# The opening of a two-block transformer kernel: another order of loads, splits and transposes

## The chip, the cores and the metric

The kernel runs on one core of one Trainium2 chip. The metric is the device time of one execution in microseconds; three runs of the kernel before are given, and their median stands for it. TensorE (PE) multiplies, VectorE (DVE), ScalarE (ACT) and GpSimd (POOL) work beside it, and SyncE (SP) issues most of the transfers. Times in the trace count from the first instruction of the profiled execution.

## The reference, cut to what matters

Two transformer blocks run one after the other on 256 rows of 1024 columns. All that the change touches is the first step of the first block: a norm of x and the product of the normed rows with w_in.

```python
u = rms_norm(h, g_mix[i])          # h = x, (1, 256, 1024) float32
z = u @ w_in[i]                    # w_in: 1024 x 4360 float32
q_a, k_a, v_a, q_b, k_b, v_b, f_b, gate_logits = jnp.split(z, SPLIT_POINTS, axis=-1)
```

Sliding-window attention, forgetting attention, gates, two further products and a gated embedding follow, then the second block with a modulation, two more branches and a gated feed-forward part. Everything is float32.

## The kernel before, in words

**Three products for one.** To keep float32's precision, each operand is split into an upper half (`w_hi`, `xT_hi`, written by ACT as a copy in the type float32r) and a lower half (`w_lo`, `xT_lo`, written by DVE as the difference to the original). PE then adds upper by upper, upper by lower and lower by upper into one PSUM bank: `mm3`, L1708.

**Units.** All weights come as a stream of units of 512 KB: two contraction tiles of 128 rows and up to 512 columns (slots `raw`, eight of them; split slots `w_hi`, `w_lo`, four). SP loads a unit, ACT writes its upper half, DVE its lower half, PE multiplies. In the first block a unit takes 12 products of 512 columns: two contraction tiles, two tiles of 128 rows, three products. The counters `hi_done`, `lo_done` and `units_used` say how many units each engine is through with. Every engine works through its own written list in order, so the order of the statements of an engine's block is the order of its work.

**x.** x arrives in four quarters of 256 columns (`load_x`, L420), each as two loads of 128 rows, one for each tile of rows. PE transposes a quarter, 128 by 128 at a time, into a PSUM bank (four transposes, L1853). ACT reads the bank and writes `xT_hi` times the norm's gain (L639 for the two tiles of the first quarter, L589 in `wide_hi` for the others, two instructions a quarter); DVE writes `xT_lo` from the same bank (L1135, L1048). The gain has to stand as columns, which is one small transpose of its own (L1897) and a copy by ACT (L635). The division by the root of the mean square comes later, when the products leave PSUM.

**The opening, by engine.** SP (L424 to L433): x's first quarter, the first unit in two loads of one contraction tile each (signals `first_in` and the slot's own), x's second quarter, unit 1 in one load, third quarter, unit 2, fourth quarter, units 3 to 7, then small vectors and tables. ACT (L632 to L660): issues the identity's and the gain's loads, copies the gain's columns, then `xT_hi` of tile 0, `w_hi` of unit 0's first tile, `xT_hi` of tile 1, `w_hi` of its second tile, then x's second quarter, unit 1, third quarter, units 2 and 3, fourth quarter, unit 4, the squares for the norm between further units. DVE (L1126 to L1156) follows with the lower halves in the same order. POOL (L491 to L501) writes four paddings with zeros and then issues two small loads, the sinks and the forget gate's bias, each spread over all 128 partitions; it then waits for the mean squares and takes the root. PE (L1893 to L1957) multiplies ones by ones six times, transposes the gain and x's first quarter, multiplies ones twice more, and goes on as follows:

```python
# unit 0, for each of its two contraction tiles: upper x upper, lower x upper, upper x lower
            if kk == 0:
                pe.wait_ge(sem("x_q1"), 32)
                transposes((3,), lambda t, k: h[:, t, (2 + k) * P:(3 + k) * P], "wt_done")
# behind unit 0 and behind unit 1
        if u < 2:
            pe.wait_ge(sem(("x_q2", "x_q3")[u]), 32)
            transposes((4 + u,), lambda t, k: h[:, t, (4 + 2 * u + k) * P:(5 + 2 * u + k) * P], "wt_done")
```

Unit u, for u of 1 to 3, starts with a wait for ACT's upper halves of x's quarter u (`wt_hi`, L1907). Units 2 and 3 are multiplied by `unit_pair_lows_last` (L1729): four products of upper by upper as soon as ACT has the unit's upper half, then the eight others in two groups of four, with a wait for DVE's halves ahead of each. From unit 4 on `unit_pair` (L1714) does all twelve behind one wait.

Of the kernel before, what the change touches and what calls it, by code (L numbers as in the profile page):

```python
# [7 lines left out]
P = 128  # L8
# [8 lines left out]
TILES = SEQ // P  # L17
# [42 lines left out]
def constants():  # L60
# [34 lines left out]
    "second_hi": "ACT: upper half of the second unit's first contraction tile", "second_lo": "DVE: its lower half",  # L95
# [76 lines left out]
def build(nc, x, p, g_mix, w_in, b_forget, swa_sinks, w_br_swa, w_br_fox, w_mix_out, g_mlp, w_ff1, w_ff2,  # L172
# [87 lines left out]
    with ExitStack() as ctx:  # L260
# [151 lines left out]
        def _(sp):  # L412
# [15 lines left out]
            load(1)  # L428
# [47 lines left out]
        def _(pool):  # L476
# [81 lines left out]
        def _(act):  # L558
# [91 lines left out]
            for kk, upper_half in enumerate((sem("second_hi"), hi_done)):  # L650
                nc.scalar.activation(w_hi[:, 1, kk, :], raw[:, st.slot[1], kk, :], ACT.Copy).then_inc(upper_half, 1)
# [365 lines left out]
        def _(dve):  # L1017
# [107 lines left out]

            nc.vector.memset(one_row[:, :], 0.0).then_inc(sem("zeros"), 1)  # L1126
# [3 lines left out]
            nc.vector.memset(ones, 1.0).then_inc(sem("ones"), 1)  # L1130
            dve.wait_ge(sem("vec_done"), 1)
            for kk, (x_upper, x_lower, upper_half, lower_half) in enumerate(((sem("x_hi"), sem("x_lo"), sem("first_hi"), sem("first_lo")),
                                                                             (sem("wt_hi"), sem("wt_lo"), hi_done, lo_done))):
# [3 lines left out]
                dve.wait_ge(upper_half, 1)  # L1137
                nc.vector.tensor_tensor(w_lo[:, 0, kk, :], raw[:, 0, kk, :], w_hi[:, 0, kk, :].bitcast(F32),
                                        ALU.subtract).then_inc(lower_half, 1)
            wt[0] = 1  # L1140
            done[0] = 1
            wide_lo((3,), xT_hi, xT_lo, 2, V_GMIX)
            for kk, (upper_half, lower_half) in enumerate(((sem("second_hi"), sem("second_lo")), (hi_done, lo_done))):
                dve.wait_ge(upper_half, 1 + kk)
                nc.vector.tensor_tensor(w_lo[:, 1, kk, :], raw[:, st.slot[1], kk, :], w_hi[:, 1, kk, :].bitcast(F32),
                                        ALU.subtract).then_inc(lower_half, 1)
# [30 lines left out]
            dve.wait_ge(sem("sinks_in"), 16)  # L1177
            nc.vector.tensor_scalar(nsink, sink, -1.0, None, ALU.mult).then_inc(sem("nsink"), 1)
            dve.wait_ge(sem("nsink"), 1)

            dve.wait_ge(sem("consts_in"), 16)
            for k in range(4):
# [6 lines left out]
                elif k == 2:  # L1189
                    dve.wait_ge(sem("pads_zero"), 3)  # L1190
                    qk_columns(1, (2, 4), kb_pad[:, :, 0, :], 0, (16 + AHEAD, 18 + AHEAD))
                    copy_T_halves(1, ka_pad, (6,), 2, 1)
            dve.wait_ge(sem("forget_in"), 16)
# [513 lines left out]
        def _(pe):  # L1707
# [20 lines left out]

            def unit_pair_lows_last(u, xh, xl, kt0, banks, last):  # L1729
# [157 lines left out]

            def ones_products(n):
# [9 lines left out]
            pe.wait_ge(sem("x_q0"), 32)  # L1898
            for bank, k, name in ((2, 0, "x_T"), (6, 1, "wt_done")):
                transposes((bank,), lambda t, kk: h[:, t, k * P:(k + 1) * P], name, 1)  # L1900
            ones_products(2)
            for c in range(5):
                banks = (2 * (c % 2), 2 * (c % 2) + 1)
                for kp in range(4):
# [12 lines left out]
                    if u == 1:  # L1917
                        for kk, (upper_half, lower_half) in enumerate(((sem("second_hi"), sem("second_lo")), (hi_done, lo_done))):
                            pe.wait_ge(upper_half, 1 + kk)
                            for t in range(TILES):  # L1920
                                nc.tensor.matmul(B[:, banks[t], :], xT_hi[:, 2 + kk, rows_of(t)], w_hi[:, 1, kk, :], start=False, stop=False)
                            if kk == 0:
                                pe.wait_ge(sem("wt_lo"), 2)
                            for t in range(TILES):
                                nc.tensor.matmul(B[:, banks[t], :], xT_lo[:, 2 + kk, rows_of(t)], w_hi[:, 1, kk, :], start=False, stop=False)
                            pe.wait_ge(lower_half, 1 + kk)
                            for t in range(TILES):
                                m = nc.tensor.matmul(B[:, banks[t], :], xT_hi[:, 2 + kk, rows_of(t)], w_lo[:, 1, kk, :], start=False, stop=False)
                        m.then_inc(units_used, 1)
# [8 lines left out]
                    else:  # L1938
                        for kk, (x_upper, upper_half, x_lower, lower_half) in enumerate((
                                (sem("x_hi"), sem("first_hi"), sem("x_lo"), sem("first_lo")), (sem("wt_hi"), hi_done, sem("wt_lo"), lo_done))):  # L1940
                            pe.wait_ge(x_upper, 1)
                            pe.wait_ge(upper_half, 1)
                            for t in range(TILES):
                                nc.tensor.matmul(B[:, banks[t], :], xT_hi[:, kk, rows_of(t)], w_hi[:, 0, kk, :], start=kk == 0, stop=False)
                            pe.wait_ge(x_lower, 1)
                            for t in range(TILES):
                                nc.tensor.matmul(B[:, banks[t], :], xT_lo[:, kk, rows_of(t)], w_hi[:, 0, kk, :], start=False, stop=False)
                            pe.wait_ge(lower_half, 1)
                            for t in range(TILES):
                                m = nc.tensor.matmul(B[:, banks[t], :], xT_hi[:, kk, rows_of(t)], w_lo[:, 0, kk, :], start=False, stop=False)  # L1950
                            if kk == 0:
                                pe.wait_ge(sem("x_q1"), 32)
# [393 lines left out]
```

## Time and profile before

| | us |
|---|---|
| runs of the kernel before | 824.09, 823.8, 824.1; median 824.09 |
| span of the profiled execution, first to last instruction | 822.3 |
| what lies around it, against the median | 1.8 |
| PE busy / DVE busy / ACT busy / POOL busy | 813.2 / 629.2 / 462.9 / 61.8 |

The profiled execution's own time outside the profiler is not given; its span is set beside the median of the three runs. PE's busy time counts a product from its start to its modelled end, so neighbouring products overlap; where the pace matters, the starts of neighbouring rows are read. A row of a timeline gives start, duration, engine, line, operation, output and inputs, shape and count, and in brackets the idle time of the engine ahead of it and what ended it. PEld is the load of the stationary operand, which runs ahead of its product.

### The profile page before, as it was taken

The page shows a single profiled execution, that of the slowest core. Times are in us where ns is not written, and L with a number is a line of the kernel's source. Part 1 is how long each engine was busy: PE and PEld are TensorE (multiplying, and loading weights), DVE is VectorE, ACT ScalarE, POOL GpSimd, SP SyncE. Part 2 cuts the span into 40 slices and gives each one's busy share as a digit, 9 for nine tenths or more (in the row PEclk, how much of TensorE's full clock was granted, in tenths as well). Part 3 has the DMA queues.
Part 4 walks back from the last instruction along what each step waited for, and adds up shares of the span by engine and source line. Part 5 has one row for each costly group of instructions (what it writes and reads, how often), then busy time and mean ns, then how long its engine had stood idle before and what let it go on. Part 6 is the DMA issues. An engine that isn't in the chain of part 4 may idle for free.

```text
span 822.3 us, 12294 instructions
## 1 busy us (share of the span) xinstructions
PE 813.2 (99%) x4272; PEld 677.6 (82%) x4272; DVE 629.2 (77%) x965; ACT 462.9 (56%) x751; POOL 61.8 (8%) x89
## 2 busy tenths in 40 slices
PE   9999999999999999999999999999999999999996
PEld 7897777898888888877978877888888888888885
DVE  5567777687888898878878997456796877677776
ACT  6657765466555555568644456446346554455444
POOL 3000000110011110301410000010000000000000
PEclk9999999999999999999999999999999999999999
DMA  9867445779999998543965574554544666655641
GB/s 290 285 195 241 134 126 186 241 278 406 341 343 324 332 331 331 190 122 104 264 221 143 166 218 136 171 154 153 180 155 127 199 188 208 202 175 171 210 129 52
DMA packets 89212, 173.15 MB, mean 211 GB/s; under 512 B 6552, under 2 KB 37000, under 8 KB 89040
## 3 DMA queue, kind: packets, MB, share of 16 engines
q1 hardware_dynamic: 83008, 142.56, 53.7%
q0 software_dynamic: 6000, 29.93, 10.4%
q8 instruction: 27, 0.44, 0.2%
q14 instruction: 17, 0.14, 0.1%
q10 hardware_dynamic: 160, 0.07, 0.0%
HBM read 170.42 MB, written 1.06 MB: 209 GB/s over the span
## 4 chain that ended last, share of the span: by engine, by line
PE 98%; issue 0%; DVE 0%; ACT 0%; POOLq 0%; POOL 0%; ACTq 0%; DVEq 0%
PE B L1710 20%; PE B L1712 20%; PE B L1711 20%; PE B L1773 15%; PE B L1776 8%; PE B L1853 2%; PE B L1788 2%; PE B L1883 2%; PE B L1861 1%; PE B L1874 1%; PE B L2127 1%; PE B L1791 1%; PE B L1819 0%; PE B L1810 0%; PE B L1821 0%; PE B L1760 0%
## 5 line engine op out<-in xcount | busy, mean ns | idle before, releaser
L1032 DVE TENSOR_TENSOR w_lo<-raw,w_hi 128x1024 fp32r<-128x1024 f32 (+3 forms) x154 | 184.8, 1209 | 49.4 <-ACT w_hi L569 48.0
L1710 PE MATMUL B<-w_hi,xT 128*128 128x512 f32 (+3 forms) x536 | 209.5, 391 | 0.0
L569 ACT ACTIVATE w_hi<-raw 128x1024 fp32r<-128x1024 f32 (+3 forms) x154 | 157.4, 1030 | 88.7 <-PE B L1712 74.4
L1712 PE MATMUL B<-w_hi,xT 128*128 128x512 f32 (+3 forms) x536 | 204.5, 381 | 0.0
L1711 PE MATMUL B<-w_lo,xT 128*128 128x512 f32 (+3 forms) x536 | 204.2, 381 | 0.0
L1710 PEld LDWEIGHTS B<-w_hi,xT 128*128 128x128 f32 x536 | 100.7, 188 | 20.7 <-issue 2.4
L1712 PEld LDWEIGHTS B<-w_hi,xT 128*128 128x128 f32 x536 | 100.7, 188 | 19.7
L1711 PEld LDWEIGHTS B<-w_lo,xT 128*128 128x128 f32 x536 | 100.9, 188 | 17.4
L1773 PE MATMUL B<-xT,w_hi 128*128 128x512 f32 x320 | 100.5, 395 | 0.0
L982 ACT ACTIVATE w_hi<-raw 128x1024 fp32r<-128x1024 f32 x60 | 62.2, 1055 | 42.5 <-PE B L1776 30.9
L1303 DVE TENSOR_TENSOR w_lo<-raw,w_hi 128x1024 fp32r<-128x1024 f32 x56 | 67.2, 1220 | 21.7 <-ACT w_hi L787 20.8
L1710 PE MATMUL B<-w_hi,sT 128*128 128x512 f32 (+1 forms) x201 | 78.9, 393 | 0.0
L1639 DVE TENSOR_TENSOR w_lo<-raw,w_hi 128x1024 fp32r<-128x1024 f32 x60 | 72.4, 1220 | 7.7 <-ACT w_hi L982 7.6
L1711 PE MATMUL B<-w_lo,sT 128*128 128x512 f32 (+1 forms) x201 | 77.9, 388 | 0.0
L1712 PE MATMUL B<-w_hi,sT 128*128 128x512 f32 (+1 forms) x201 | 77.8, 387 | 0.0
L787 ACT ACTIVATE w_hi<-raw 128x1024 fp32r<-128x1024 f32 x56 | 57.5, 1053 | 35.0 <-PE B L1776 30.6
L1776 PEld LDWEIGHTS B<-xT,w_lo 128*128 128x128 f32 x320 | 60.1, 188 | 14.1
L1773 PE MATMUL B<-sT,w_hi 128*128 128x512 f32 x224 | 70.3, 395 | 0.0
L1776 PE MATMUL B<-xT,w_lo 128*128 128x256 f32 x320 | 62.9, 278 | 0.0
L1311 DVE SCALAR_TENSOR_TENSOR Z<-Z,small 128x1536 f32<-128x1536 f32 x28 | 50.7, 1811 | 0.0
L1776 PEld LDWEIGHTS B<-sT,w_lo 128*128 128x128 f32 x224 | 42.1, 188 | 9.9
L1773 PEld LDWEIGHTS B<-xT,w_hi 128*128 128x128 f32 x320 | 49.4, 189 | 0.9 <-DVE Z L1625 0.2
(270 smaller groups left out, 1071.1 us busy)
## 6 DMA issues: line engine op xcount, KB each, us to landing
raw<-in_w_in_dram SPq DMA_DIRECT2D x79, 512.0 KB, 3.9
raw<-in_w_ff_dram SPq DMA_DIRECT2D x64, 512.0 KB, 7.6
Z<-in_w_ada_dram POOLq DMA_DIRECT2D x32, 768.0 KB, 7.6
raw<-in_w_ffn_gate_dram SPq DMA_DIRECT2D x44, 256.0 KB, 3.3
raw<-in_w_ffn_up_dram SPq DMA_DIRECT2D x44, 256.0 KB, 3.9
raw<-in_w_ffn_down_dram SPq DMA_DIRECT2D x20, 512.0 KB, 4.3
raw<-in_w_mix_out_dram SPq DMA_DIRECT2D x8, 512.0 KB, 3.7
raw<-in_w_ple_gate_dram SPq DMA_DIRECT2D x8, 512.0 KB, 4.3
```

Of the source, the lines that this page charges most:

```text
L569: nc.scalar.activation(w_hi[:, u % SPLIT, :, 0:n], raw[:, st.slot[u], :, 0:n], ACT.Copy).then_inc(hi_done, 1)
L787: nc.scalar.activation(w_hi[:, u % SPLIT, :, :], raw[:, st.slot[u], :, :], ACT.Copy).then_inc(hi_done, 1)
L982: nc.scalar.activation(w_hi[:, u % SPLIT, :, :], raw[:, st.slot[u], :, :], ACT.Copy).then_inc(hi_done, 1)
L1032: nc.vector.tensor_tensor(w_lo[:, u % SPLIT, :, 0:n], raw[:, st.slot[u], :, 0:n], w_hi[:, u % SPLIT, :, 0:n].bitcast(F32), ALU.subtract).t ...
L1303: nc.vector.tensor_tensor(w_lo[:, u % SPLIT, :, :], raw[:, st.slot[u], :, :], w_hi[:, u % SPLIT, :, :].bitcast(F32), ALU.subtract).then_in ...
L1311: nc.vector.scalar_tensor_tensor(ada_acc[:, 1536 * q:1536 * (q + 1)], ada_raw[:, q, :], silu_now, ada_acc[:, 1536 * q:1536 * (q + 1)], ALU ...
L1639: nc.vector.tensor_tensor(w_lo[:, u % SPLIT, :, :], raw[:, st.slot[u], :, :], w_hi[:, u % SPLIT, :, :].bitcast(F32), ALU.subtract).then_in ...
L1710: nc.tensor.matmul(bank, xh, wh, start=start, stop=False)
L1711: nc.tensor.matmul(bank, xh, wl, start=False, stop=False)
L1712: return nc.tensor.matmul(bank, xl, wh, start=False, stop=stop)
L1773: nc.tensor.matmul(B[:, i, :], w_hi[:, s, kk, cols], x2[:, kt0 + kk, :, :].rearrange("p e n -> p (e n)"), start=first and kk == 0, stop=False)
L1776: m = nc.tensor.matmul(B[:, i, SEQ:2 * SEQ], w_lo[:, s, kk, cols], x2[:, kt0 + kk, 0, :], start=False, stop=last and kk == 1)
```

## The change

1. **SP.** A quarter of x comes in one load of both tiles of rows instead of two. Unit 1 comes in two loads of one contraction tile each (`second_in` and the slot's signal) instead of one.
2. **ACT.** The upper half of unit 0's first tile is written first of all, ahead of the copy of the gain's columns and of `xT_hi`. ACT no longer writes the upper half of unit 1's first tile.
3. **DVE.** The ones are written first. The lower half of unit 0's first tile comes ahead of x's lower halves; both tiles of x then come ahead of the unit's second lower half. DVE writes both halves of unit 1's first tile itself, ahead of x's second quarter. The negated sinks move some 25 us back.
4. **PE.** One product of ones instead of two ahead of unit 0. The transposes of x's second quarter stand ahead of the last two products of unit 0, those of the third quarter behind six of unit 1's twelve products, those of the fourth behind the first four of unit 2. Units 0 and 1 are multiplied in another order.
5. **POOL.** The two small loads are issued behind the root of the first norm.

```diff
@@ SP
-                for t in range(TILES):
-                    sp.dma_start(h[:, t, c0:c0 + n], x[0, t * P:(t + 1) * P, c0:c0 + n]).then_inc(sem(name), 16)
+                sp.dma_start(h[:, :, c0:c0 + n], x[0].rearrange("(t p) n -> p t n", p=P)[:, :, c0:c0 + n]).then_inc(sem(name), 16)
...
-            load(1)
+            for kk, name in enumerate((sem("second_in"), landed[1])):
+                sp.dma_start(raw[:, st.slot[1], kk, :], w_in1[(2 + kk) * P:(3 + kk) * P, 0:512]).then_inc(name, 16)
@@ POOL
+            pool.wait_ge(sem("neg_half"), 1)
+            root(0)
             pool.dma_start(sink, ...
             pool.dma_start(bf, ...
-            pool.wait_ge(sem("neg_half"), 1)
-            root(0)
@@ ACT
+            act.wait_ge(sem("first_in"), 16)
+            nc.scalar.activation(w_hi[:, 0, 0, :], raw[:, 0, 0, :], ACT.Copy).then_inc(sem("first_hi"), 1)
             act.wait_ge(sem("vec_T"), 1)
             nc.scalar.activation(vec[:, 0:8], B[:, 7, 0:8], ACT.Copy).then_inc(sem("vec_done"), 1)
...
-                if kk == 0:
-                    act.wait_ge(sem("first_in"), 16)
-                    nc.scalar.activation(w_hi[:, 0, 0, :], raw[:, 0, 0, :], ACT.Copy).then_inc(sem("first_hi"), 1)
...
             wide_hi((3,), xT_hi, 2, V_GMIX)
             act.wait_ge(landed[1], st.landed[1])
-            for kk, upper_half in enumerate((sem("second_hi"), hi_done)):
-                nc.scalar.activation(w_hi[:, 1, kk, :], raw[:, st.slot[1], kk, :], ACT.Copy).then_inc(upper_half, 1)
+            nc.scalar.activation(w_hi[:, 1, 1, :], raw[:, st.slot[1], 1, :], ACT.Copy).then_inc(hi_done, 1)
             done[0] = 2
             wide_hi((4,), xT_hi, 4, V_GMIX)
             split_to(3)
@@ DVE
+            nc.vector.memset(ones, 1.0).then_inc(sem("ones"), 1)
...
+            opening_lo(0, 0, sem("first_hi"), 1, sem("first_lo"))
             dve.wait_ge(sem("vec_done"), 1)
...
+            opening_lo(0, 1, hi_done, 1, lo_done)
+            dve.wait_ge(sem("second_in"), 16)
+            nc.vector.tensor_copy(w_hi[:, 1, 0, :], raw[:, st.slot[1], 0, :]).then_inc(sem("second_hi"), 1)
+            opening_lo(1, 0, sem("second_hi"), 1, sem("second_lo"))
             wide_lo((3,), xT_hi, xT_lo, 2, V_GMIX)
...
+            opening_lo(1, 1, hi_done, 2, lo_done)
@@ PE
+            def opening_transposes(name, bank, k0):
+
+                pe.wait_ge(sem(name), 16)
+                transposes((bank,), lambda t, k: h[:, t, (k0 + k) * P:(k0 + k + 1) * P], "wt_done")
...
+                if u == 2:
+                    opening_transposes("x_q3", 5, 6)
...
-            ones_products(2)
+            ones_products(1)
...
+                        pe.wait_ge(sem("second_hi"), 1)
+                        products(banks, xT_hi, 2, w_hi, 1, 0)
+                        pe.wait_ge(sem("second_lo"), 1)
+                        products(banks, xT_hi, 2, w_lo, 1, 0)
+                        pe.wait_ge(hi_done, 2)
+                        products(banks, xT_hi, 3, w_hi, 1, 1)
+                        opening_transposes("x_q2", 4, 4)
+                        pe.wait_ge(sem("wt_lo"), 2)
+                        products(banks, xT_lo, 2, w_hi, 1, 0)
+                        products(banks, xT_lo, 3, w_hi, 1, 1)
+                        pe.wait_ge(lo_done, 2)
+                        products(banks, xT_hi, 3, w_lo, 1, 1).then_inc(units_used, 1)
...
+                        pe.wait_ge(sem("x_hi"), 1)
+                        pe.wait_ge(sem("first_hi"), 1)
+                        products(banks, xT_hi, 0, w_hi, 0, 0, True)
+                        pe.wait_ge(sem("first_lo"), 1)
+                        products(banks, xT_hi, 0, w_lo, 0, 0)
+                        pe.wait_ge(sem("x_lo"), 1)
+                        products(banks, xT_lo, 0, w_hi, 0, 0)
+                        pe.wait_ge(sem("wt_hi"), 1)
+                        pe.wait_ge(hi_done, 1)
+                        products(banks, xT_hi, 1, w_hi, 0, 1)
+                        pe.wait_ge(sem("wt_lo"), 1)
+                        products(banks, xT_lo, 1, w_hi, 0, 1)
+                        opening_transposes("x_q1", 3, 2)
+                        pe.wait_ge(lo_done, 1)
+                        products(banks, xT_hi, 1, w_lo, 0, 1).then_inc(units_used, 1)
```

`products` is a pair of products, one for each tile of rows, of one contraction tile.

## Rows read from the trace of the kernel before

**Rows 1.** The page's part 4: the chain that ended last, by engine.

```profile
PE 98%; issue 0%; DVE 0%; ACT 0%; POOLq 0%; POOL 0%; ACTq 0%; DVEq 0%
```

**Rows 2.** Timeline of PE, 0 to 25 us: start, duration, instruction.

```profile
4.30 0.27 PE L1897 MATMUL B<-cst,vrows 8*128 8x8 f32 x1
4.54 1.12 PE L1853 MATMUL B<-cst,h 128*128 128x128 f32 x4
...
6.47 0.75 PE L1944 MATMUL B<-w_hi,xT 128*128 128x512 f32 x2
7.06 0.63 PE L1947 MATMUL B<-w_hi,xT 128*128 128x512 f32 x2
...
8.04 0.66 PE L1853 MATMUL B<-cst,h 128*128 128x128 f32 x4
8.46 0.70 PE L1944 MATMUL B<-w_hi,xT 128*128 128x512 f32 x2
9.00 0.63 PE L1947 MATMUL B<-w_hi,xT 128*128 128x512 f32 x2
...
10.08 0.65 PE L1853 MATMUL B<-cst,h 128*128 128x128 f32 x4
...
13.34 0.60 PE L1853 MATMUL B<-cst,h 128*128 128x128 f32 x4
13.70 1.18 PE L1735 MATMUL B<-w_hi,xT 128*128 128x512 f32 x4
14.71 1.08 PE L1744 MATMUL B<-w_hi,xT 128*128 128x512 f32 x4
...
19.27 0.39 PE L1710 MATMUL B<-w_hi,xT 128*128 128x512 f32 x1
```

**Rows 3.** The chain in order of time, 0 to 45 us: start, length, line.

```profile
5.66 0.85 PE B L1891 x2
...
7.22 0.47 PE B L1947 x2
```

**Rows 4.** Timeline of ACT, 0 to 20 us.

```profile
4.61 0.18 ACT L635 ACTIVATE vec<-B 128x8 f32<-128x8 f32 x1 [1.38 <-PE B L1897]
5.33 0.47 ACT L639 ACTIVATE xT<-B,vec 128x256 fp32r<-128x256 f32 x1 [0.55 <-PE B L1853]
5.71 0.62 ACT L643 ACTIVATE w_hi<-raw 128x512 fp32r<-128x512 f32 x1
...
8.74 0.84 ACT L589 ACTIVATE xT<-B,vec 128x256 fp32r<-128x256 f32 x2 [1.53 <-PE B L1853]
...
12.24 1.06 ACT L569 ACTIVATE w_hi<-raw 128x1024 fp32r<-128x1024 f32 x1 [0.63 <-DMA raw<-in_w_in_dram]
...
15.35 0.82 ACT L589 ACTIVATE xT<-B,vec 128x256 fp32r<-128x256 f32 x2
16.06 1.05 ACT L569 ACTIVATE w_hi<-raw 128x1024 fp32r<-128x1024 f32 x1
```

**Rows 5.** Timeline of DVE, 5 to 10 us.

```profile
6.36 0.69 DVE L1138 TENSOR_TENSOR w_lo<-raw,w_hi 128x512 fp32r<-128x512 f32 x1
...
9.61 0.87 DVE L1048 SCALAR_TENSOR_TENSOR xT<-B,vec,xT 128x256 fp32r<-128x256 f32 x2 [1.56 <-ACT xT L589]
```

**Rows 6.** Timeline of SP's queue, 0 to 3 us.

```profile
0.89 0.87 SPq L422 DMA_DIRECT2D h<-in_x_dram  x2
1.81 0.90 SPq L426 DMA_DIRECT2D raw<-in_w_in_dram  x2
```

**Rows 7.** Transfers issued from 1.75 to 2.2 us: KB each, median us to landing.

```profile
raw<-in_w_in_dram SPq DMA_DIRECT2D x1, 256.0 KB, 3.4
```

**Rows 8.** Windows: busy time of each engine, PEclk, DMA share, GB/s.

```profile
10.00:11.00 1.00, 1.00 (x7) 0.88 (x7) 1.00 (x3) 0.84 (x3) 0.00 (x0) 1.00 0.87 120
```

**Rows 9.** Transfer queues, 9 to 11.5 us: packets, MB, share of 16 engines.

```profile
q0 software_dynamic: 49, 0.01, 30.5%
```

**Rows 10.** Waits of ACT, 15 to 60 us: total, times, longest.

```profile
ACT w_hi L569 <- DMA raw<-in_w_in_dram: 1.1, 1, 1.1
```

More of the change, by code:

```diff
@@ L94 @@
     "ident_in": "identity", "first_in": "first contraction tile of the first unit", "first_hi": "ACT: its upper half", "first_lo": "DVE: its lower half", "consts_in": "the other constants", "x_q0": "x, first quarter of the columns", "x_q1": "x, second quarter", "x_q2": "x, third quarter of its columns", "x_q3": "x, the last",
-    "second_hi": "ACT: upper half of the second unit's first contraction tile", "second_lo": "DVE: its lower half",
+    "second_in": "first contraction tile of the second unit", "second_hi": "DVE: upper half of the second unit's first contraction tile", "second_lo": "DVE: its lower half",
     "x_T": "PE: x's first contraction tile transposed", "x_hi": "ACT: upper half of x's first contraction tile", "x_lo": "DVE: its lower half",
@@ L1129, in _, with opening_lo @@
             nc.vector.memset(halves[:, :], 0.5)
-            nc.vector.memset(ones, 1.0).then_inc(sem("ones"), 1)
+            def opening_lo(slot, kk, upper_half, count, lower_half):
+                dve.wait_ge(upper_half, count)
+                nc.vector.tensor_tensor(w_lo[:, slot, kk, :], raw[:, st.slot[slot], kk, :], w_hi[:, slot, kk, :].bitcast(F32),
+                                        ALU.subtract).then_inc(lower_half, 1)
+            opening_lo(0, 0, sem("first_hi"), 1, sem("first_lo"))
             dve.wait_ge(sem("vec_done"), 1)
-            for kk, (x_upper, x_lower, upper_half, lower_half) in enumerate(((sem("x_hi"), sem("x_lo"), sem("first_hi"), sem("first_lo")),
-                                                                             (sem("wt_hi"), sem("wt_lo"), hi_done, lo_done))):
+            for kk, (x_upper, x_lower) in enumerate(((sem("x_hi"), sem("x_lo")), (sem("wt_hi"), sem("wt_lo")))):
                 dve.wait_ge(x_upper, 1)
@@ L1136, in _ @@
                                                xT_hi[:, kk, :].bitcast(F32), ALU.mult, ALU.subtract).then_inc(x_lower, 1)
-                dve.wait_ge(upper_half, 1)
-                nc.vector.tensor_tensor(w_lo[:, 0, kk, :], raw[:, 0, kk, :], w_hi[:, 0, kk, :].bitcast(F32),
-                                        ALU.subtract).then_inc(lower_half, 1)
             wt[0] = 1
-            done[0] = 1
+            opening_lo(0, 1, hi_done, 1, lo_done)
+            dve.wait_ge(sem("second_in"), 16)
+            nc.vector.tensor_copy(w_hi[:, 1, 0, :], raw[:, st.slot[1], 0, :]).then_inc(sem("second_hi"), 1)
+            opening_lo(1, 0, sem("second_hi"), 1, sem("second_lo"))
             wide_lo((3,), xT_hi, xT_lo, 2, V_GMIX)
[L1143 to L1146, printed above, removed]
+            opening_lo(1, 1, hi_done, 2, lo_done)
             done[0] = 2
@@ L1192, in _ @@
                     copy_T_halves(1, ka_pad, (6,), 2, 1)
+            dve.wait_ge(sem("sinks_in"), 16)
+            nc.vector.tensor_scalar(nsink, sink, -1.0, None, ALU.mult).then_inc(sem("nsink"), 1)
+            dve.wait_ge(sem("nsink"), 1)
             dve.wait_ge(sem("forget_in"), 16)
@@ L1885, in pair_scores, with products @@
                 m.then_inc(sem(name), 2)
+            def products(banks, rows, k, w, slot, kk, first=False):
+                for t in range(TILES):
+                    m = nc.tensor.matmul(B[:, banks[t], :], rows[:, k, rows_of(t)], w[:, slot, kk, :], start=first, stop=False)
+                return m
             def ones_products(n):
@@ L1917, in _ @@
                     if u == 1:
[L1918 to L1929, printed above, removed]
+                        pe.wait_ge(sem("second_hi"), 1)
[10 more added lines that the diff above has]
+                        products(banks, xT_hi, 3, w_lo, 1, 1).then_inc(units_used, 1)
                     elif u in (2, 3):
@@ L1938, in _ @@
                     else:
[L1939 to L1952, printed above, removed]
-                                transposes((3,), lambda t, k: h[:, t, (2 + k) * P:(3 + k) * P], "wt_done")
@@ L1954, in _ @@
-                        m.then_inc(units_used, 1)
-                    if u < 2:
-                        pe.wait_ge(sem(("x_q2", "x_q3")[u]), 32)
-                        transposes((4 + u,), lambda t, k: h[:, t, (4 + 2 * u + k) * P:(5 + 2 * u + k) * P], "wt_done")
+                        pe.wait_ge(sem("x_hi"), 1)
+                        pe.wait_ge(sem("first_hi"), 1)
+                        products(banks, xT_hi, 0, w_hi, 0, 0, True)
+                        pe.wait_ge(sem("first_lo"), 1)
```

5 lines of the change are left out of this document (1 added, 4 removed).

## The prediction, made before the changed kernel ran

> **What bounds the kernel now.** I read the page first. The chain that ended last is 98% PE [rows 1]: what moves PE's work in the opening moves the end by as much, since no share of another engine past 0% is left in which PE could wait for something that the opening does not move. So the question is when PE begins unit 4, where the change ends: 19.27 us [rows 2]. Next I read PE's timeline up to there, then ACT's, because ACT releases PE there. Three things are to be seen.
>
> First, PE is nearly full already. Two products take 0.47 [rows 3], so the 48 of units 0 to 3 need 24 x 0.47 = 11.2 of the 12.8 us from 6.47 to 19.27; three groups of transposes, 0.36 to 0.42 each (8.04 to 8.46, 13.34 to 13.70), need 1.2. Only some 0.4 is idle. The first product can come at best when x's first upper half is there: it starts at 5.33 and lasts 0.47 [rows 4], so some 0.5 us can be won ahead of 6.47.
>
> Second, PE's early instructions are slow: two products of ones take 0.85 in the chain at 5.66, two products 0.47 at 7.22 [rows 3]. That is 0.43 and 0.23 us for 512 columns, the clock's lower level of 1.2 GHz and its upper one of 2.4, though the windows print 1.00 throughout. The rise lies between 6.47 and 7.06, where two products take 0.59 [rows 2].
>
> Third, transfers are no longer PE's release past x's third quarter. ACT waits for unit 2's landing until 12.24 [rows 4]; of the work from 15 us on a single instruction, the split of unit 3 that runs across 15, has waited for a landing, 1.1 [rows 10]. Between 10 and 11 us the transfer engines were 87% busy and moved 120 GB/s, with 49 packets of POOL's queue taking 30.5% of the time of 9 to 11.5 us for 0.01 MB [rows 8, 9]. These are POOL's two small loads; they cost the others some 0.7 us.
>
> **The change, part by part.** *First products earlier.* The first weights were issued at 1.81 and landed 3.4 later, at 5.2 [rows 6, 7]. One x load less ahead of them is half of 0.87 [rows 6], so they land near 4.75; if the stream of bytes and not the issue sets it, at 5.2 still. I take 4.75, the row's own duration from the earlier issue, and keep 5.2. ACT now waits for them ahead of everything. Splitting takes 0.62 and frees ACT 0.1 before its end, the gain's copy 0.18 [rows 4], and a wait of ACT for its own copy some 0.1: x's upper half starts at about 5.55 instead of 5.33 and ends at 6.02. In the kernel before, the split ended at 6.33 and the first product began 0.14 later [rows 2, 4]; now it begins at 6.16, 0.31 earlier. It meets the lower clock for longer, so the pair ends at 6.16 + 0.43 + 0.23 = 6.82, 0.24 earlier than 7.06 [rows 2]. The dropped product of ones costs nothing, as PE waits for ACT there.
>
> *Unit 0, then a first new wait.* Four pairs at 0.47 follow to 8.68, the transposes of the second quarter (0.41) to 9.09, the last pair (0.54 behind transposes: 8.46 to 9.00 [rows 2]) to 9.63. Their waits are covered: a tile of the unit's lower half takes DVE 0.69, two of x's 0.87 [rows 5]. But unit 1 starts with x's second quarter from ACT. ACT began 0.28 after the product behind the transposes (8.46 to 8.74) and needed 0.84 [rows 2, 4]. So PE goes on at 9.09 + 0.28 + 0.84 + 0.14 = 10.35 and has one pair to cover 1.26 us: it stands 0.72. Before, three pairs and another group of transposes lay there.
>
> *Unit 1, then a second.* Three pairs (0.54 + 0.47 + 0.47) end at 11.83, the third quarter's transposes at 12.24, three more pairs at 13.70. ACT's order is unchanged behind them: the third quarter's upper half, and only then unit 2's. It starts the first at 12.52, hands over after 0.71 (15.35 to 16.06) and needs 1.06 [rows 4]: 14.29, and PE goes on at 14.43. Another 0.73 is lost, at a place where unit 2 has long landed: it landed at 12.24 with POOL's small loads in its way and lands earlier without them. What this part of the change frees in the transfers is therefore not on the path.
>
> *Units 2 and 3.* Four products behind a pause take 1.01 (13.70 to 14.71), the fourth quarter's transposes 0.41, four products behind them 1.01, four more 0.92, unit 3 three times 0.92 [rows 2]: 14.43 + 1.01 + 0.41 + 1.01 + 0.92 + 2.76 = 20.54. The fourth quarter's halves are ready by then: ACT begins 0.28 behind the transposes, at 16.1, and its 0.84 and DVE's 0.87 [rows 4, 5] end near 17.0 and 17.9; PE needs them at 17.8 and 19.6. Unit 4's two halves come behind them, ACT's 1.05 and DVE's of at most twice 0.69, and are done by 19.4, ahead of 20.5.
>
> **The sum.** Unit 4 starts at 20.5 instead of 19.27: -0.24 for the first pair, -0.2 for waits on x's quarters that go, +0.80 and +0.84 for the two new waits with their restart, small differences in the rest, in all +1.2. Nothing later takes it back, as what lies behind is paced by PE [rows 1].
>
> *The rest at nothing.* SP issues three loads fewer; the transfers were busy, so this shifts no landing that counts. DVE's copy for unit 1 is not in the trace: its nearest rows are half of 0.87, for half the columns, and 0.69, for a subtraction of its shape [rows 5]; it is wanted at 10.35, and its load follows that of x's second quarter, which was there by 8.04 [rows 2], so either end is covered. The earlier ones meet the wait that ends at 4.30 [rows 2]. POOL's two loads now stand behind the root, ahead of two small loads of the gates' bias that only the second block's modulation asks for. DVE asks for the moved two behind the split of unit 22; PE, at twelve products of 0.23 a unit from 19.27 on, is past 55 us then. What they take from the other transfers, again 0.7, meets an ACT that no longer waits for any [rows 10]. The sinks' negation, a small instruction, stands in DVE's list ahead of a wait for PE's chunk and hides in it. If any of these covers were gone, each would cost under 0.7.
>
> The sum is made on the profiled span: 822.3 + 1.2 = 823.5, and with the 1.8 around it against the median of 824.1, 825.3.
>
> **The rivals.** *A, the new waits are covered.* If ACT's chains end sooner than these rows say, by what is no longer in their way (ACT does one split less for unit 1), only the gains are left: 0.24, the waits of 0.1 and 0.2 on x's quarters (8.04 and 10.08 are late starts [rows 2]) and unit 2's earlier landing: 824.1 - 0.6 = 823.5. Against it: the split that ACT no longer does lies between two waits, not in either chain. Chance 0.15.
>
> *B, the clock rises later.* PE's work ahead of unit 0 shrinks by a product of ones, and a pause of 0.3 comes ahead of the first product. If the upper level comes only with the end of unit 0, its last 10 products cost 0.2 more each and its transposes some 0.4 in all: 2.4, of which the first new wait gives nothing back, as ACT waits for PE there. That is 824.1 + 1.2 + 2.4 = 827.7; half as late, 826.5. It decides as soon as products past 7.1 us still take 0.43. For it: the windows do not show the rise, so nothing in this trace tells what set it. Against it: PE is idle by only some 0.3 us more than before. Chance 0.12. The Trainium skill (TensorE: Matmul & The Clock Gate, Part 1) says that the array starts at the half clock, that activity lifts it, and that the point varies from run to run; by that rule alone 826.5 would be as open as 825.3. The three runs within 0.3 us speak for a steadier point.
>
> *C, the first weights land as late as before.* Then ACT, which waits for them ahead of the gain, splits at 5.2 and PE's first product comes at 6.6: +0.45 on the sum, 825.7. The other end, a landing before 4.5, gives the first product at 5.95, bound by x's transposes, and 825.1. Chance of C 0.13.
>
> **How the numbers follow.** The forecast has 0.60, at 825.3 (its own range 824.7 to 825.9), A 0.15, B 0.12, C 0.13. About 0.2%, 1.65 us, is what a measurement of this kernel can tell from no change: 822.4 to 825.75. The forecast lies inside. Slower by more: B's 0.12, half of C and about 0.15 of the forecast, 0.27. Faster by more: no case reaches 822.4, and 0.04 is left for what I have not seen. The range 823.2 to 826.5 takes in A, with the 0.3 by which the three runs differ, C, and the nearer half of B.
>
> **What the profile would show.** Right: PE's first product near 6.2; gaps of 0.7 ahead of unit 1 (near 10.3, ended by ACT's upper half of x) and ahead of unit 2 (near 14.4, ended by unit 2's upper half); unit 4 at 20.5; the dip to 120 GB/s gone from 10 us. Wrong: no such gaps and unit 4 before 19.3 (A); products of 0.43 past 7.1 us (B); ACT's first split past 5.2 (C).

## The result and the profile after

Eight runs of the changed kernel took 825.41 to 827.58 us, median 827.08, against 824.09 for the kernel before: a ratio of 1.0031 over all eight (1.0036 of the medians), with a 95% interval of 1.0023 to 1.0040. It is slower, by more than the 0.2% that a measurement tells and by more than the range reached (826.5). The eight runs fall into two groups: 825.41, 825.74 and 826.16, and five from 826.97 to 827.58. The profiled one is of the upper group, 827.23, with a span of 825.6, that is 3.3 more than before.

The chain that ended last, by engine, of the changed kernel (part 4 of the page); before it was 98% PE [rows 1]:

```profile
PE 94%; DVE 2%; issue 1%; ACT 1%; DMA 1%; POOLq 0%; POOL 0%; ACTq 0%; SPq 0%; DVEq 0%
```

These shares are no measure of the loss. Of the chain, 48 us lie outside PE now, but only 9 of them ahead of 16.5 us; 31 lie between 328 and 356 us, and e9 below, a kernel as fast as the one before, has 32 in the same work (325 to 353 us there) and 95% PE. What was lost in the opening, PE's timeline of the changed kernel shows; L1911 is the transpose of the gain, L1861 those of x, L1905 the products of ones, L1899 the helper `products`:

```profile
4.55 0.24 PE L1911 MATMUL B<-cst,vrows 8*128 8x8 f32 x1 [0.42 <-DMA vrows<-in_g_mix_dram]
4.96 1.12 PE L1861 MATMUL B<-cst,h 128*128 128x128 f32 x4 [0.16 <-DMA h<-in_x_dram]
5.72 0.78 PE L1905 MATMUL B<-ones_r 128*128 128x512 f32 x1
6.87 1.22 PE L1899 MATMUL B<-w_hi,xT 128*128 128x512 f32 x2 [0.37 <-ACT xT L641]
7.89 1.05 PE L1899 MATMUL B<-w_lo,xT 128*128 128x512 f32 x2
8.74 2.32 PE L1899 MATMUL B<-w_hi,xT 128*128 128x512 f32 x6
10.90 0.60 PE L1861 MATMUL B<-cst,h 128*128 128x128 f32 x4
11.26 0.70 PE L1899 MATMUL B<-w_lo,xT 128*128 128x512 f32 x2
12.43 0.72 PE L1899 MATMUL B<-w_hi,xT 128*128 128x512 f32 x2 [0.47 <-ACT xT L589]
...
15.28 0.63 PE L1899 MATMUL B<-w_lo,xT 128*128 128x512 f32 x2
16.49 1.15 PE L1741 MATMUL B<-w_hi,xT 128*128 128x512 f32 x4 [0.57 <-ACT w_hi L569]
...
22.47 0.39 PE L1711 MATMUL B<-w_hi,xT 128*128 128x512 f32 x1
```

Unit 4 starts at 22.47 instead of 19.27 [rows 2], 3.20 later, and the span is 3.3 longer: the whole loss arises ahead of unit 4. Read by starts, it has four parts. The first product starts at 6.87 instead of 6.47, 0.40 later. From there to 8.74 two pairs take 1.87, that is 0.47 a product, and the six products from 8.74 on take 2.16 to the transposes at 10.90: most of unit 0 ran at the lower clock, which in the kernel before ended by 7.06 [rows 2]. Ahead of unit 1 PE stands from 11.26 + 0.54 = 11.80 to 12.43, for ACT's second quarter of x. Ahead of unit 2 it stands from 15.28 + 0.47 = 15.75 to 16.49, for ACT's upper half of unit 2. (The brackets count idle time from the modelled end of a product and are shorter.)

ACT's timeline of the changed kernel, to be set beside rows 4:

```profile
5.61 0.63 ACT L635 ACTIVATE w_hi<-raw 128x512 fp32r<-128x512 f32 x1 [2.37 <-DMA raw<-in_w_in_dram]
6.15 0.16 ACT L637 ACTIVATE vec<-B 128x8 f32<-128x8 f32 x1
6.34 0.84 ACT L641 ACTIVATE xT<-B,vec 128x256 fp32r<-128x256 f32 x2
...
11.54 0.84 ACT L589 ACTIVATE xT<-B,vec 128x256 fp32r<-128x256 f32 x2 [3.84 <-PE B L1861]
...
14.56 0.84 ACT L589 ACTIVATE xT<-B,vec 128x256 fp32r<-128x256 f32 x2 [1.66 <-PE B L1861]
15.29 2.00 ACT L569 ACTIVATE w_hi<-raw 128x1024 fp32r<-128x1024 f32 x2
```

ACT stood until 5.61 for the first weights, though these were issued earlier than before; only then came the gain's columns and x. And at 14.56 it takes the third quarter of x ahead of unit 2, whose data have long been there: the row at 15.29 has no wait.

The transfers in two windows of the changed kernel (busy time by engine, PEclk, DMA share, GB/s), and the landing of the first quarter of x, now one load:

```profile
2.00:3.00 1.00, 1.00 (x3) 0.79 (x3) 0.00 (x0) 1.00 (x1) 1.00 (x2) 1.00 0.70 70
10.00:11.00 1.00, 1.00 (x5) 0.75 (x4) 0.00 (x0) 0.00 (x0) 0.00 (x0) 1.00 1.06 371
```

```profile
h<-in_x_dram SPq DMA_DIRECT2D x1, 256.0 KB, 4.0
```

The same window of the kernel before, and its first load of x:

```profile
2.00:3.00 1.00, 1.00 (x4) 0.77 (x3) 0.00 (x0) 1.00 (x1) 1.00 (x2) 1.00 0.74 215
```

```profile
h<-in_x_dram SPq DMA_DIRECT2D x1, 128.0 KB, 2.6
```

The dip to 120 GB/s at 10 us [rows 8] is gone with POOL's loads. But at 2 to 3 us only 70 GB/s moved instead of 215, and x's first quarter was there 4.0 after its issue at 0.89, at 4.9; before, PE's transposes began at 4.54 [rows 2].

### The profile page after: what moved, and what is told of

The parts are those of the page before. It is cut to its first block, busy times and chain, and to the rows that moved or that the text cites. A ratio compares the mean times of both kernels' runs of the same rounds, so it can differ in the third digit from the quotient of the medians.

```text
span 825.6 us, 12289 instructions
## 1 busy us (share of the span) xinstructions
PE 814.6 (99%) x4271; PEld 678.6 (82%) x4271; DVE 629.8 (76%) x966; ACT 462.4 (56%) x750; POOL 61.9 (8%) x89
## 3 DMA queue, kind: packets, MB, share of 16 engines
HBM read 170.42 MB, written 1.06 MB: 208 GB/s over the span
## 4 chain that ended last, share of the span: by engine, by line
PE 94%; DVE 2%; issue 1%; ACT 1%; DMA 1%; POOLq 0%; POOL 0%; ACTq 0%; SPq 0%; DVEq 0%
PE B L1711 19%; PE B L1713 19%; PE B L1712 19%; PE B L1781 15%; PE B L1784 8%; PE B L1861 2%; PE B L1796 2%; PE B L1891 2%; PE B L1869 1%; PE B L1882 1%; PE B L2137 1%; PE B L1799 1%; DVE w_lo L1030 1%; PE B L1899 1%; DMA raw<-in_w_in_dram 1%
```

## The experiments

Twelve kernels ran. Each was timed beside the kernel before on the same chip, whose median was 823.9 to 824.0 in every set; the changed kernel was not timed again, so a difference to its 827.08 goes across sets. A profile shows the clock's rise for one run alone; for the others it is read from the time.

**e1, more products of ones.** The changed kernel with PE busier ahead of unit 0.

```diff
-            ones_products(6)
+            ones_products(7)
...
-            ones_products(1)
+            ones_products(2)
```

> Changed kernel with seven products of ones instead of six at the start and two instead of one ahead of unit 0; all else as changed. Theory (the clock's rise at 10.4 us instead of 6.6 follows from the idle time that the change left on PE ahead of unit 0): products take 0.23 us from about 7 us on, unit 0 is through near 10.5 instead of 11.8, and the time falls by 1.3 to 1.6 against the changed kernel, to about 825.6. Rival (the rise falls where it does whatever PE did before): rows of 0.43 us up to 10 us in this profile too, or a rise that differs between runs, time 826.5 to 827.5.

Median 825.43, 1.65 less than the changed kernel. Eight of ten runs lie within 825.30 and 825.69, two at 827.4 and 827.65. The profiled run is one of the eight (825.37); PE's timeline of it:

```profile
6.51 0.73 PE L1899 MATMUL B<-w_hi,xT 128*128 128x512 f32 x2
7.09 0.62 PE L1899 MATMUL B<-w_lo,xT 128*128 128x512 f32 x2
7.54 1.52 PE L1899 MATMUL B<-w_hi,xT 128*128 128x512 f32 x6
...
9.26 0.71 PE L1899 MATMUL B<-w_lo,xT 128*128 128x512 f32 x2
10.43 0.73 PE L1899 MATMUL B<-w_hi,xT 128*128 128x512 f32 x2 [0.46 <-ACT xT L589]
...
14.49 1.18 PE L1741 MATMUL B<-w_hi,xT 128*128 128x512 f32 x4 [0.57 <-ACT w_hi L569]
...
20.50 0.39 PE L1711 MATMUL B<-w_hi,xT 128*128 128x512 f32 x1
```

Six products take 1.36 (7.54 to 8.90) instead of 2.16, and both waits ahead of units 1 and 2 are untouched. Unit 4 comes 1.97 earlier than in the changed kernel; 0.36 of that is an earlier landing in this run (first product at 6.51), the rest the clock. With its rise in time, the changed kernel is where the forecast put it: 825.4 against 825.3. A small part of this is luck: the first product came 0.35 later than the forecast's 6.16, and the way from there to unit 4 was 0.39 shorter than forecast. That the rival has something too, runs that differ, the two upper runs show. The changed kernel had three of eight runs in its lower group, so with so few runs the step to eight of ten is weaker evidence than e4's.

**e4, the other side: the kernel before with one product of ones less.**

```diff
-            ones_products(2)
+            ones_products(1)
```

> Kernel before with one product of ones instead of two ahead of unit 0; all else as before. Theory (the number of products ahead of unit 0 sets the clock's rise): products of 0.43 us up to about 10 us, unit 4 some 1.5 us later than 19.27, time about 825.6. Rival (one product less is not enough, or the rise is not set by this): rows as before, 824.1.

Four runs lie at 823.66 to 824.17 and six at 825.11 to 825.73; the profiled one, 823.70, is of the lower group, and in its profile the rise came as early as before, unit 4 at 18.93:

```profile
6.43 0.70 PE L1944 MATMUL B<-w_hi,xT 128*128 128x512 f32 x2 [0.39 <-ACT w_hi L643]
6.97 0.61 PE L1947 MATMUL B<-w_hi,xT 128*128 128x512 f32 x2
```

So neither text was right as a rule for all runs. One product less, which the sum put at nothing, splits the runs into two groups, 1.6 us apart by their means; the kernel before had at most one run above 825 in each set of 8 to 33.

**e2, two loads for a quarter of x again.**

```diff
-                sp.dma_start(h[:, :, c0:c0 + n], x[0].rearrange("(t p) n -> p t n", p=P)[:, :, c0:c0 + n]).then_inc(sem(name), 16)
+                for t in range(TILES):
+                    sp.dma_start(h[:, t, c0:c0 + n], x[0, t * P:(t + 1) * P, c0:c0 + n]).then_inc(sem(name), 16)
```

> Changed kernel with a quarter of x in two loads again; all else as changed. Theory (a load of both tiles of rows begins to move bytes later than one of 128 rows): x's first quarter lands near 4.5 us instead of 4.9, the first weights near 5.2 instead of 5.6, PE's first product at about 6.5 instead of 6.87, time 0.4 less if the clock rises as late as in the changed kernel, 1.5 to 1.9 less if the earlier start brings the rise forward too. Rival (the first weights, issued before, take the engines from x): landings as in the changed kernel, no gain.

Median 825.43; seven runs at 824.88 to 825.60, three at 826.59 to 827.40. The window of 2 to 3 us and the first transposes and products of its profile (825.43):

```profile
2.00:3.00 1.00, 1.00 (x3) 0.79 (x3) 0.00 (x0) 1.00 (x1) 1.00 (x2) 1.00 0.75 221
```

```profile
4.64 0.93 PE L1862 MATMUL B<-cst,h 128*128 128x128 f32 x4 [0.31 <-DMA h<-in_x_dram]
...
6.59 0.74 PE L1900 MATMUL B<-w_hi,xT 128*128 128x512 f32 x2 [0.79 <-ACT xT L642]
```

221 GB/s again instead of 70, transposes 0.32 earlier and the first product 0.28 earlier than in the changed kernel. For x the theory holds. For the first product one profile each is thin: e1 and e3, with the merged loads, had it at 6.51 and 6.65 too. ACT got the first weights at 5.34 here: even with x in two loads, splitting them first does not bring the first product ahead of the 6.47 of before, since they land no sooner.

**e5, the merge by itself, in the kernel before.** The four x loads as in the change, nothing else.

```diff
-                for t in range(TILES):
-                    sp.dma_start(h[:, t, c0:c0 + n], x[0, t * P:(t + 1) * P, c0:c0 + n]).then_inc(sem(name), 16)
+                sp.dma_start(h[:, :, c0:c0 + n], x[0].rearrange("(t p) n -> p t n", p=P)[:, :, c0:c0 + n]).then_inc(sem(name), 16)
```

> Kernel before with each quarter of x in one load of both tiles of rows; all else as before. Theory (the merged load begins to move bytes later and lands later): PE's first transposes of x start near 4.9 us instead of 4.54, the first product near 6.8 instead of 6.47, so +0.3 at the least, and where the longer idle time also lets the clock rise later, +1.8: runs of two groups, near 824.3 and near 825.8. Rival (fewer issues bring everything behind forward, and the merge costs nothing): first transposes at 4.3 to 4.5, time 824.0 or less, one group.

Median 824.51, ratio 1.0007 (0.9997 to 1.0017): eight runs at 824.12 to 824.82 and two at 825.5 and 825.8. The profiled run is one of the two:

```profile
4.99 1.11 PE L1852 MATMUL B<-cst,h 128*128 128x128 f32 x4
...
6.92 1.19 PE L1943 MATMUL B<-w_hi,xT 128*128 128x512 f32 x2
7.91 1.05 PE L1946 MATMUL B<-w_hi,xT 128*128 128x512 f32 x2
8.76 1.05 PE L1949 MATMUL B<-w_lo,xT 128*128 128x512 f32 x2
```

The first product comes 0.45 later than in the kernel before, and products still take 0.43 at 8.76. What PE waited for ahead of these transposes was not x, which landed near 4.6, but the gain's rows, a load of ACT's queue: their transpose began at 4.82, 0.52 later than before. The times are as expected, though the interval on the time alone would not have shown it.

**e3, the order.** The changed kernel with two statements at other places.

```diff
                         products(banks, xT_lo, 0, w_hi, 0, 0)
+                        opening_transposes("x_q1", 3, 2)
...
                         products(banks, xT_lo, 1, w_hi, 0, 1)
-                        opening_transposes("x_q1", 3, 2)
@@ ACT
             done[0] = 2
+            split_to(2)
             wide_hi((4,), xT_hi, 4, V_GMIX)
```

> Changed kernel with two statements moved: the transposes of x's second quarter behind the first three pairs of unit 0 (as before the change), and ACT's upper half of unit 2 ahead of x's third quarter. Theory (two new waits of PE come from the order, 0.6 ahead of unit 1 and 0.8 ahead of unit 2): both idle times vanish from PE's rows and the time falls by 1.2 to 1.5, to about 825.7. Rival (the waits only absorb what the transfers would cost anyway): PE waits at the same places for a landing instead, time within 0.4 of the changed kernel.

Median 825.29, 1.8 less than the changed kernel; runs from 823.93 to 825.91. PE's timeline of the profiled run, 825.68:

```profile
9.38 1.05 PE L1862 MATMUL B<-cst,h 128*128 128x128 f32 x4
10.09 1.30 PE L1900 MATMUL B<-w_hi,xT 128*128 128x512 f32 x4
11.22 0.63 PE L1900 MATMUL B<-w_lo,xT 128*128 128x512 f32 x2
11.69 0.62 PE L1900 MATMUL B<-w_hi,xT 128*128 128x512 f32 x2
...
14.42 0.62 PE L1900 MATMUL B<-w_lo,xT 128*128 128x512 f32 x2
14.87 1.09 PE L1742 MATMUL B<-w_hi,xT 128*128 128x512 f32 x4
...
20.82 0.39 PE L1712 MATMUL B<-w_hi,xT 128*128 128x512 f32 x1
```

Unit 2 follows 0.45 after the last pair of unit 1, and no pause is left ahead of unit 1 either, which begins at 11.69, 0.47 after the last pair of unit 0, though this run kept the lower clock until about 10 us (transposes at 9.38 take 0.71 instead of 0.36). Unit 4 comes 1.65 earlier than in the changed kernel, 0.22 of it by an earlier first product. The two waits are the order's own.

**e6, POOL's loads by themselves.** This is the kernel before with the two small loads behind the root and the sinks' negation moved as in the change.

> Kernel before with POOL's two small loads behind the root and the sinks' negation behind the column copies; all else as before. Theory (they take 0.7 us of the transfer engines, but no landing that they delay releases PE): the windows show over 300 GB/s from 10 to 11 us, ACT takes unit 2 at 11.6 instead of 12.24, PE's rows move by under 0.3, time 823.7 to 824.1. Rival (unit 2's landing is what paces PE in units 2 and 3): unit 4 starts 0.6 earlier, time 823.4.

Median 823.86, ratio 1.0001 (0.9991 to 1.0011). The window, ACT's split of unit 2 and PE's unit 4, of its profile:

```profile
10.00:11.00 1.00, 0.96 (x7) 0.89 (x8) 1.00 (x3) 0.73 (x2) 0.00 (x0) 1.00 1.06 368
```

```profile
11.46 1.06 ACT L569 ACTIVATE w_hi<-raw 128x1024 fp32r<-128x1024 f32 x1
```

```profile
19.19 0.39 PE L1709 MATMUL B<-w_hi,xT 128*128 128x512 f32 x1
```

The transfers win a window of 368 GB/s instead of 120, unit 2 is split 0.78 earlier [rows 4, 8], and PE moves by 0.08. A transfer that no one on the path waits for gives nothing, as the sum had it.

**e7, all three taken back**: the edits of e1, e2 and e3 together.

> Changed kernel with all three taken back at once: more products of ones, two loads a quarter of x, transposes of the second quarter and unit 2's upper half at their earlier places. Theory (three separate losses that add up): no idle time of PE ahead of units 1 and 2, first product near 6.5, clock up by 7 us in nearly all runs, unit 4 near 19.2, time 823.8 to 824.2, level with the kernel before. Rival (something else of the change still costs, POOL's moved loads or DVE's copy): unit 4 near 19.2 but a time of 824.6 or more.

Median 824.08, ratio 1.0003 (0.9993 to 1.0012), runs from 823.67 to 824.96 without an upper group; unit 4 at 18.96 in the profiled run, 823.67. The three together account for the change; what is left of it is level with the kernel before. They are not three separate terms: by the medians e1, e2 and e3 alone give 1.65, 1.65 and 1.8, in sum 5.1, and together 3.0. e1 and e2 each gain for the most part by a larger share of runs in the lower group, which can be had only once.

**e10**: as e7, with three products of ones ahead of unit 0.

> As the kernel with three taken back, with three products of ones ahead of unit 0 instead of two. Theory (PE's idle 0.8 us ahead of unit 0 can still let the rise come late): all runs within 0.8 us of each other, median 823.7 to 823.9. Rival (the third product only delays unit 0 in runs at the lower clock): median 824.1 or more.

Median 824.12: no gain, the first product at 6.82. The median is the rival's case; all runs lie within 0.72 us of each other, as the theory had it (1.29 in e7).

**e9, the kernel before with more ones**: seven at the start, the ones written first, POOL's loads as in e6.

> Kernel before with POOL's two small loads later, the ones written first and seven products of ones instead of six at the start; the order of the opening as before. Theory (busier PE ahead of unit 0 brings the clock's rise forward, and the order before was sound): transposes of x at the upper clock in some runs, unit 4 at 18.9 to 19.2, time 823.5 to 823.9, no run past 824.8. Rival (the rise cannot come earlier than it did): rows and time of the kernel before, 824.0.

Median 823.87, ratio 0.9999 (0.9990 to 1.0008); unit 4 at 19.25, not earlier. All eleven runs lie within 823.72 and 824.22: no run of the upper group, but no gain in the others. As the kernel before had one such run of 33 in the same set, this does not show that the seventh product of ones does away with them.

**e8, DVE takes the first split.** As e7, with one product of ones ahead of unit 0, and

```diff
@@ ACT
-            act.wait_ge(sem("first_in"), 16)
-            nc.scalar.activation(w_hi[:, 0, 0, :], raw[:, 0, 0, :], ACT.Copy).then_inc(sem("first_hi"), 1)
@@ DVE
+            dve.wait_ge(sem("first_in"), 16)
+            nc.vector.tensor_copy(w_hi[:, 0, 0, :], raw[:, 0, 0, :]).then_inc(sem("first_hi"), 1)
@@ PE: transposes of x's second quarter behind the fourth pair of unit 0
```

> As the kernel with three taken back, but DVE instead of ACT writes the upper half of the first weights, so that ACT takes the gain and x at once, one product of ones ahead of unit 0, and the transposes of x's second quarter behind the fourth pair. Theory (the first product waits for a split that ACT does in series with x): first product near 6.0, unit 4 near 18.9, time 823.5 to 823.8 in runs whose clock rises early. Rival (what is won at the start is lost to the wait for x's second quarter or to a later rise): unit 4 at 19.2 or later, time 824.0 or more.

Median 824.3, ratio 1.0011 (1.0001 to 1.0020), six runs at 824.14 to 824.33 and four at 825.78 to 826.08: the rival's case, unit 4 at 19.39. The first product came at 6.47, not 6.0, and waited for DVE. DVE's two copies of the same shape in its profile, and POOL's last padding:

```profile
5.15 1.17 DVE L1137 CAST w_hi<-raw 128x512 fp32r<-128x512 f32 x1 [3.76 <-DMA raw<-in_w_in_dram]
...
8.35 0.42 DVE L1147 CAST w_hi<-raw 128x512 fp32r<-128x512 f32 x1
```

```profile
4.13 1.92 POOL L490 MEMSET Z<- 128x2176 f32 x1
```

The one that began while POOL wrote took 1.17 and ended at 6.32, 0.27 after POOL's row did; the other took 0.42.

**e11, POOL's paddings later**, and **e12, two products of ones with it.**

```diff
+            pool.wait_ge(sem("second_lo"), 1)
             zero(ka_pad[:, :, :, :])
```

> As the kernel in which DVE writes the first weights' upper half, with POOL's four paddings written behind unit 1's first lower half instead of at the start. Theory (DVE's copy of the first weights took 1.17 us instead of 0.42 because POOL was writing its paddings until 6.05): the copy takes about 0.42, PE's first product comes near 5.7 instead of 6.47, and unit 4 0.5 to 0.75 earlier, near 18.8, if the landings of x's second quarter and unit 2 allow it. Rival (the copy was slow because transfers wrote the same memory): still about 1.1 us, first product near 6.4.

> As the last, with two products of ones ahead of unit 0 instead of one. Theory (the runs near 825.8 are those in which the clock rises late, and one more product of ones prevents most): at most two of the runs in the upper group, median 823.3 to 823.8. Rival (the second product of ones stands in the way of unit 0): first product 0.2 to 0.4 later than with one, median 824.0 or more.

The copy and its consequences in the profile of e11, DVE, PE and ACT:

```profile
5.03 0.43 DVE L1138 CAST w_hi<-raw 128x512 fp32r<-128x512 f32 x1 [3.64 <-DMA raw<-in_w_in_dram]
```

```profile
5.63 0.73 PE L1902 MATMUL B<-w_hi,xT 128*128 128x512 f32 x2 [0.17 <-ACT xT L641]
...
13.81 1.19 PE L1744 MATMUL B<-w_hi,xT 128*128 128x512 f32 x4 [1.07 <-ACT xT L591]
```

```profile
11.97 1.06 ACT L571 ACTIVATE w_hi<-raw 128x1024 fp32r<-128x1024 f32 x1 [2.24 <-DMA raw<-in_w_in_dram]
```

The copy takes 0.43 and the first product comes at 5.63, 0.84 ahead of the kernel before. Yet the median is 823.95, ratio 1.0000 (0.9991 to 1.0009): what was won is lost ahead of unit 2, whose data land at 11.97 only. ACT waits for them ahead of x's third quarter, and PE for ACT, 1.07. Unit 4 comes at 19.84 in this profile, that of the slowest of the eleven runs, 824.61. Here the transfers are the bound that the forecast said they were not in the changed kernel. e12 (median 824.15) has its first product at 5.60, so the second product of ones is not in the way, and waits 0.59 at the same place; none of its runs is above 825.10. Its median is the rival's and its first product the theory's; and e11, with one product of ones, already has no run in an upper group. No version ran that is faster than the kernel before by more than the measurement tells.

## Why the prediction was wrong

**The first product: a gain of 0.31 was a loss of 0.40.** The step that failed is "One x load less ahead of them is half of 0.87 [rows 6], so they land near 4.75". The first weights were issued 0.41 earlier, at 1.40 behind one load instead of two, and landed at 5.6 in the profile after. In the four profiles with merged loads (changed, e1, e3, e5) they landed at 5.2 to 5.6, in the ten with two loads at 5.0 to 5.6: what the earlier issue won was lost in all four, and a landing near 4.75 was not seen. In this order of ACT the first product follows some 1.25 behind ACT's start on these weights (5.26 and 6.51 in e1, 5.34 and 6.59 in e2, 5.40 and 6.65 in e3, 5.61 and 6.87 after). The wait of ACT for its own copy, put at 0.1, was 0.03 (6.31 to 6.34).

This is case C, "The first weights land as late as before", with its 6.6 for the first product; the profile after is 0.3 beyond it. What took the gain is the merged load of x ahead of the weights, which began to move bytes later: 70 to 120 GB/s at 2 to 3 us in those four profiles against 204 to 226 in the ten. The term put at nothing, "the transfers were busy, so this shifts no landing that counts", failed with it: x and the gain's rows came later as well. How much of the 0.40 the merge costs in the median run is less sure: e5 has it at 0.5 by the medians, with an interval that takes in no change.

**The clock: 1.46 of the 1.93 by which the sum missed.** Unit 4 was put at 20.54 and came at 22.47. The first product gave 0.71 of the difference (6.87 against 6.16), unit 0 at the lower clock 1.46 (4.93 from the first product to the end of the unit, against 3.47), the rest -0.24 in all. This is read from a profile of the upper group. This was case B, at 0.12, priced at 826.5 to 827.7; the median is 827.08. The step that failed is "The dropped product of ones costs nothing, as PE waits for ACT there". Its cover was time, but the product did more than fill time: e4 shows that this one statement puts six of ten runs 1.6 us higher, and in e1, with two more products, eight of ten runs of the changed kernel are in the lower group instead of three of eight. "PE is idle by only some 0.3 us more than before" was wrong as well: in the profile after, PE waited 0.4 for the gain's rows, 0.4 for x's first upper half and 0.2 for x itself; PE's rows of the profile before show none of these waits.

That the late landing and the lower clock are one chain is argued, not shown: e2, with three upper runs of ten, and e5, with two, fit it, but the runs are few. Nor is the number of products the whole of it: e8 and e11 have the same number and differ only in when POOL writes its paddings (they were timed in different sets), and four of ten runs of the one are late and none of eleven of the other. What decides in which runs the rise comes late, no run here settles: in its profile e7 waits 0.78 ahead of the first product and none of its ten runs is in an upper group, e4 waits 0.39 and six of ten are.

**The two new waits: right in place, mechanism and size.** 0.72 and 0.73 were forecast; 0.63 and 0.74 were measured, ended by the same instructions of ACT. e3 removes both by order alone. Case A falls: ACT did each chain in the 0.84 and 1.06 of the rows.

**The rest at nothing: right but for the dropped product and the landings named above.** POOL's loads gave and cost nothing (e6), DVE's copy for unit 1 was covered (8.34 to 8.76, wanted at 12.43), the sinks' negation hid in DVE's list (at 66.1 instead of 23.6, so 42 us later and not 25), units 2 and 3 took 5.98 from their first product to unit 4 against 6.11 forecast, and the 3.20 at unit 4 reached the end undiminished, 3.3. In the three runs of the lower group, 825.41 to 826.16, the forecast of 825.3 nearly holds. Both conditions that the sum took as given, an early landing and an early rise, failed, and B and C had been weighed as cases that exclude each other, at 0.12 and 0.13; both came together in the profile after.

## What to carry to other kernels

A product that fills a wait at the start is not free to drop: look at what pace the products behind it run, from the starts of neighbouring rows, before and after. When operand preparation is moved next to its use, count the chain from PE's transpose through ACT and back (here 1.2 to 2.2 us from the end of the transposes) and see that as much PE work stands between, and keep an engine's in-order list from putting a late item ahead of one that is ready. Merging two loads saves an issue, but where the first bytes are what everybody waits for, the smaller loads of this kernel had them sooner.

## What the runs showed of the hardware

**A merged load starts later.** x's first quarter as one load of 256 rows of 1 KB landed 3.7 to 4.0 us after its issue at 0.89 in four profiles, at 4.6 to 4.9; as two loads of 128 rows the first half landed after 2.6 or 2.7, the second 2.5 to 3.3 after an issue 0.45 later, at 3.8 to 4.6. The difference is at the start, in the bytes moved from 2 to 3 us. The gain's rows, issued by ACT, were late with it: PE waited for them until 4.55 to 4.89 in those four profiles, and transposed them at 4.06 to 4.49 without a wait in the others. What in the queue takes this time, the trace does not show.

**The same copy on DVE took 0.42 or 1.17 us**, by whether POOL was writing memory. The Trainium skill (SBUF — State Buffer, SBUF: two separate sides) says that VectorE in a two-port mode and GpSimd take turns at a shared pair of ports for a whole instruction. The trace agrees that POOL's writing holds the copy up: 1.17 beside POOL's 1.92 row, 0.42 and 0.43 with POOL idle, and e11 moved nothing else. That the copy waits out POOL's whole instruction it does not show: the copy ended 0.27 after POOL's row, sooner than its own 0.42.

**The clock's rise differs between runs of one kernel.** The lower group of e4 and its upper one are 1.6 us apart, about the 1.46 that unit 0 lost in the profile after, where most of its products took 0.43 instead of 0.23 us. The profiled runs agree: those of the changed kernel (827.23), e3 (825.68) and e5 (825.5) have products of 0.43 past 8.5 us, those of e1, e2, e4 and e8 do not. In e7's profile, and in those of e8, e11 and e12, the rise came ahead of 5 us, in e7's the transposes of x at 4.60 taking 0.41 to the next row instead of 0.77; there it gave PE nothing, as PE waited for x's upper half until 6.50.

```profile
4.60 0.66 PE L1863 MATMUL B<-cst,h 128*128 128x128 f32 x4
5.01 0.71 PE L1907 MATMUL B<-ones_r 128*128 128x512 f32 x2
6.50 0.74 PE L1901 MATMUL B<-w_hi,xT 128*128 128x512 f32 x2 [0.78 <-ACT xT L642]
```
